# A decoder layer on eight cores: q and output projections folded into the cross-attention memory

## What was changed

With A = w_q K^T (scaled in the exp) and VW = V w_o, per head, the scores of a unit are h A and the attention's output is p VW, so that q and the output projection are not computed for the prompt. Pass 0 makes `AT` and `VW` (2 MB each in bf16) and stores them to DRAM; pass 1 loads them. The sample tokens still use w_q and w_o. Scores are now made per 128 tokens with the tokens on the partitions; the softmax takes its row maximum, and the normalised weights are transposed for the second product. The arena's offsets now come from a plan made ahead of the build.

```diff
-              w_q_v, s_wq = load_w("w_q", w_q_d, 8, D)
+              if has_s:
+                  w_q_v, s_wq = load_w("w_q", w_q_d, 8, D)
...
-              for t_i, us in tiles:
-                  c0, n = tcols(us)
-                  if us[0] == 8:
-                      sample_tail()
-                  for j in range(8):
...
-                      pairs = [(w_q_v[:, k, j * 128:(j + 1) * 128], Av[:, k, c0:c0 + n]) for k in range(8)]
...
+              if has_s:
+                  sample_tail()
...
               free_conv()
+              if ps_i == 0:
+                  w_qt_v, s_wqt = load_w("w_qt", w_qt_d, 8, D)
+              else:
+                  AR.alloc("AT", 8 * D * 2)
...
+                  AR.alloc("VW", 8 * D * 2)
...
+                  P.dma("sp", lambda e: e.dma_start(out=ATv, in_=at_d.rearrange("p (k m) -> p k m", k=8)),
+                        writes=[x for y in s_AT for x in y], extra=keep_toks)
+                  P.dma("sp", lambda e: e.dma_start(out=VWv, in_=vw_d.rearrange("p (i d) -> p i d", i=8)),
+                        writes=[x for y in s_VW for x in y], extra=keep_toks)
               w_o_v, s_wo = load_w("w_o", w_o_d, 8, D)
...
+                  for wi in range(2):
+                      for mc in range(2):
+                          kv_turn(wi, mc)
...
+                  for k in range(8):
+                      for hp in range(2):
...
+                                      ins = e.matmul(out=psf(bi)[:, hh * 256:hh * 256 + 256],
+                                                     lhsT=w_qt_v[:, 2 * h + dc, k * 128:(k + 1) * 128],
+                                                     rhs=kvtv[:, 0, 2 * h + dc, :], start=(dc == 0), stop=(dc == 1))
...
+                              pairs = [(kvtv[:, 1, 2 * h + dc, mc * 128:(mc + 1) * 128],
+                                        w_o_v[:, 2 * h + dc, n2 * 512:(n2 + 1) * 512]) for dc in range(2)]
...
+                  keep_toks.append(P.dma("sp", lambda e: e.dma_start(out=at_d.rearrange("p (k m) -> p k m", k=8), in_=ATv),
+                                         reads=[x for y in s_AT for x in y]))
...
+              NB = 3
...
+              def att_scores(u):
+                  i = u % NB
+                  c0, n = ucols(u)
+                  for hp in range(2):
+                      bi, bs = bank()
+                      pairs = [(Av[:, k, c0:c0 + n], ATv[:, k, hp * 512:(hp + 1) * 512]) for k in range(8)]
+                      mm_group(psf(bi), pairs, [s_A[f][u] for f in range(8)] + [s_AT[k][hp] for k in range(8)], bs)
...
+                      dve(lambda e, bi=bi, mx=mx: e.tensor_reduce(
+                          out=mx, in_=psf(bi).rearrange("p (h m) -> p h m", h=2), axis=AX.X, op=ALU.max),
+                          [bs], [s_mx[i][hp]])
+                      dve(lambda e, mx=mx, nm=nm: e.tensor_scalar(out=nm, in0=mx, scalar1=-0.0625, scalar2=None,
+                                                                  op0=ALU.mult), [s_mx[i][hp]], [s_mx[i][hp]])
+                      for hh in range(2):
+                          h = 2 * hp + hh
+                          act(lambda e, bi=bi, hh=hh, h=h: e.activation(
+                              out=pev[:, i, h, :], in_=psf(bi)[:, hh * 256:hh * 256 + 256], func=AF.Exp, scale=0.0625,
+                              bias=smv[:, i, 1, h:h + 1], accum_out=smv[:, i, 2, h:h + 1]),
+                              [bs, s_mx[i][hp]], [s_pe[i][h], s_sum[i][h]])
+
+              def att_norm(u):
+                  i = u % NB
+                  dve(lambda e: e.reciprocal(out=smv[:, i, 3, :], in_=smv[:, i, 2, :]), s_sum[i], [s_rc[i]])
+                  for h in range(4):
+                      dve(lambda e, h=h: e.tensor_scalar(out=pev[:, i, h, :], in0=pev[:, i, h, :],
+                                                         scalar1=smv[:, i, 3, h:h + 1], scalar2=None, op0=ALU.mult),
+                          [s_pe[i][h], s_rc[i]], [s_pe[i][h]])
+
+              def att_turn(u):
...
+                          ins = e.transpose(out=pb[:, f, :], in_=pev[:, i, f // 2, (f % 2) * 128:(f % 2) * 128 + 128],
+                                            identity=idb)
...
+                  dve(lambda e: e.tensor_copy(out=pTv[:, i, :, :], in_=pb), [bs], [s_pT[i]])
+
+              pn3 = ProjNorm(C_GFFN, Bv, s_B, hsv, s_hs)
+
+              def att_out(u):
+                  i = u % NB
+                  pn3.unit(u, [pTv[:, i, f, :] for f in range(8)], [s_pT[i]] + [x for y in s_VW for x in y], VWv, s_VW[7][1])
+
+              for u in range(8 + 2):
+                  if u < 8:
+                      att_scores(u)
+                  if 1 <= u < 9:
+                      att_norm(u - 1)
+                      att_turn(u - 1)
+                  if u >= 2:
+                      att_out(u - 2)
```

More of the change, by code:

```diff
@@ L132, with __init__ @@
 class Arena:
-    def __init__(self, ap, nbytes):
+    def __init__(self, ap, nbytes, plan=None):
         self.ap = ap
         self.nbytes = nbytes
+        self.plan = plan
         self.live = {}
         self.dead = []
-        self.peak = 0
+        self.spans = []
+        self.clock = 0
     def alloc(self, name, nbytes):
         assert name not in self.live, name
[L143 to L158, removed]
-        inherit = {}
[L160 to L165, removed]
+        size = (nbytes + 63) // 64 * 64
+        n = len(self.spans)
+        off = self.plan[n] if self.plan is not None else 0
+        self.clock += 1
+        self.spans.append([size, self.clock, None, name])
+        inherit = {}
+        if self.plan is not None:
+            for (o, sz, toks) in self.dead:
+                if o < off + size and off < o + sz:
+                    _merge(inherit, toks)
+            self.dead = [(o, sz, t) for (o, sz, t) in self.dead if not (o >= off and o + sz <= off + size)]
+        self.live[name] = dict(off=off, size=size, req=nbytes, slots=[], inherit=inherit, n=n)
         return name
@@ L185, in free @@
         r = self.live.pop(name)
+        self.clock += 1
+        self.spans[r["n"]][2] = self.clock
         toks = dict(r["inherit"])
@@ L190, in free, with place @@
         self.dead.append((r["off"], r["size"], toks))
+def place(spans, nbytes):
+    end = 1 + max(max(f, l or 0) for _, f, l, _ in spans)
+    life = [(sz, f, l if l is not None else end) for sz, f, l, _ in spans]
+    rng = np.random.RandomState(7)
+    best = None
+    for trial in range(400):
+        w = [(l - f) ** 0.5 * sz for sz, f, l in life] if trial % 2 else [float(sz) for sz, f, l in life]
+        if trial > 1:
+            w = [x * (0.5 + r) for x, r in zip(w, rng.rand(len(w)))]
+        off = [None] * len(life)
+        peak = 0
+        for i in sorted(range(len(life)), key=lambda i: (life[i][2] != end, -w[i])):
+            sz, f, l = life[i]
+            busy = sorted((off[j], off[j] + life[j][0]) for j in range(len(life))
+                          if off[j] is not None and life[j][1] < l and f < life[j][2])
+            pos = 0
+            for a, b in busy:
+                if a - pos >= sz:
+                    break
+                pos = max(pos, b)
+            off[i] = pos
+            peak = max(peak, pos + sz)
+        if best is None or peak < best[0]:
+            best = (peak, off)
+        if peak <= nbytes:
+            return off
+    raise RuntimeError("arena of %d needs %d" % (nbytes, best[0]))
 class _Stop(Exception):
@@ L197, in build_program, with _build @@
 def build_program(limit=None):
+    return _build(_build(None, limit), limit)
+def _build(plan, limit=None):
     nc = bass.Bass("TRN2", target_bir_lowering=False)
@@ L226, in build_program @@
     w_o_d = din("w_o", [D, D])
+    w_qt_d = din("w_qt", [D, D])
+    at_d = nc.dram_tensor("at_keep", [128, 8 * D], BF16, kind="Internal").ap()
+    vw_d = nc.dram_tensor("vw_keep", [128, 8 * D], BF16, kind="Internal").ap()
     w_g_d = din("w_gate", [D, DFF])
@@ L248, in build_program @@
         sems = {k: es.enter_context(nc.semaphore(k)) for k in P.sem_keys()}
-        AR = Arena(arena_t[:], ARENA_BYTES)
+        AR = Arena(arena_t[:], ARENA_BYTES, plan)
         bank_slots = [Slot(excl=True) for _ in range(8)]
@@ L291, in build_program @@
         AR.alloc("B", 8 * 1040 * 2)
-        AR.alloc("KT", 8 * 256 * 2)
-        AR.alloc("V", 2 * D * 2)
         AR.alloc("gth", 4 * 32 * 2)
@@ L307, in build_program @@
         Bv = AR.view("B", BF16, "p (f t) -> p f t", f=8)
-        KTv = AR.view("KT", BF16, "p (f m) -> p f m", f=8)
-        Vv = AR.view("V", BF16, "p (c d) -> p c d", c=2)
         gthv = AR.view("gth", BF16, "p (c t) -> p c t", c=4)
@@ L321, in build_program @@
         s_B = [[AR.slot("B") for _ in range(9)] for _ in range(8)]
-        s_KT = [AR.slot("KT") for _ in range(8)]
-        s_V = [AR.slot("V") for _ in range(2)]
         s_gth = AR.slot("gth")
@@ L477, in build_program @@
         out_toks = []
+        keep_toks = []
         def load_x_unit(ps_i, u):
@@ L980, in one_pass @@
```

(175 more changed lines are left out.)

## The program it belongs to

```python
def mem_kv(mem, g_mem, w_k, w_v):
    m = rmsnorm(mem, g_mem)
    k = (m @ w_k).reshape(B, 256, 4, 256)
    v = (m @ w_v).reshape(B, 256, 4, 256)
    return k, v

def cross_attn(h, k, v, w_q, w_o):
    q = (h @ w_q).reshape(B, L, 4, 256)
    s = jnp.einsum('blhd,bmhd->bhlm', q, k) / math.sqrt(256)
    p = jax.nn.softmax(s, axis=-1)
    o = jnp.einsum('bhlm,bmhd->blhd', p, v).reshape(B, L, 1024)
    return o @ w_o

x = x + cross_attn(rmsnorm(x, g_attn), mk, mv, w_q, w_o)
h = rmsnorm(x, g_ffn)
x = x + (jax.nn.silu(h @ w_gate) * (h @ w_up)) @ w_down
```

## The kernel as it stood

| | before |
|---|---|
| median of 3 runs | 1170.15 us (1169.37 to 1264.01) |
| the profiled execution | 1166.86 us, span of its slowest core 1165.3 us |
| TensorE busy | 1016.3 us, 87% of the span |
| VectorE, ScalarE busy | 568.6 us (49%), 436.2 us (37%) |
| chain that ended last, by engine | PE 76%, DVE 7%, DMA 6%, ACT 6%, issue 4% |
| granted TensorE clock, by core | 0.945 to 0.951 of full speed |

### One profiled run, no edit

One profiled execution on the slowest core, in us unless ns is written; L12 is line 12 of the kernel. 1 busy time (PEld: TensorE's weight loads), 2 busy tenths in 40 slices (PEclk: granted clock), 3 DMA queues, 4 the chain that ended last, 5 costly groups with the idle time before them and its releaser, 6 DMA issues.

```text
span 1165.3 us, 18373 instructions; the slowest of 8 cores (1162.2 to 1165.3 us)
## 1 busy us (share of the span) xinstructions
PE 1016.3 (87%) x5904; PEld 525.8 (45%) x5904; DVE 568.6 (49%) x1083; ACT 436.2 (37%) x816; POOL 69.0 (6%) x92
## 2 busy tenths in 40 slices
PE   1796998967989999999993499997998999999993
PEld 1345774424444444444441246763444444444441
DVE  4554437410454646566345686345254345245347
ACT  6422358234763231423216621476375111110115
POOL 1000000000301111110000000001000000000000
PEclk9997999977999999999997799998998999999997
DMA  9604207651799999895175304031980065254103
GB/s 240 111 1 73 36 3 123 94 103 36 142 157 129 131 151 142 135 138 72 29 109 178 112 1 74 2 53 24 159 130 1 10 100 73 38 82 61 22 1 147
DMA packets 62094, 99.63 MB, mean 85 GB/s; under 512 B 2760, under 2 KB 33608, under 8 KB 61973
## 3 DMA queue, kind: packets, MB, share of 16 engines
q0 software_dynamic: 54608, 74.65, 44.1%
q1 hardware_dynamic: 7397, 23.82, 6.3%
HBM read 162.40 MB, written 12.12 MB: 150 GB/s over the span
## 4 chain that ended last, share of the span: by engine, by line
PE 76%; DVE 7%; DMA 6%; ACT 6%; issue 4%; POOL 0%; DVEq 0%; ACTq 0%; SPq 0%; POOLq 0%
PE ps L273 74%; DMA arena<-w_in 4%; DMA y<-arena 2%; DVE arena L491 2%; ACT arena L380 1%; ACT arena L393 1%; PE ps L407 1%; DVE arena L430 1%; DVE arena L1104 1%; PE ps L1131 1%; ACT L1344 1%; DVE arena L1346 1%; DVE arena L667 1%; ACT L382 0%; DMA arena<-x 0%
## 5 line engine op out<-in xcount | busy, mean ns | idle before, releaser
L273 PE MATMUL ps<-arena 128*128 128x512 bf16 (+2 forms) x5304 | 960.9, 339 | 32.1 <-ACT arena L830 10.7
L273 PEld LDWEIGHTS ps<-arena 128*128 128x128 bf16 x5304 | 479.1, 98 | 497.5 <-issue 86.9
L430 DVE TENSOR_TENSOR arena<-arena,ps 128x512 f32<-128x512 f32 (+1 forms) x272 | 182.3, 685 | 65.4 <-PE ps L273 53.6
L1346 DVE TENSOR_TENSOR arena<-ps,arena 128x512 bf16<-128x512 f32 (+1 forms) x110 | 63.1, 587 | 225.4 <-PE ps L273 160.1
L1344 ACT ACTIVATE arena<-ps 128x512 f32<-128x512 f32 (+1 forms) x110 | 55.3, 514 | 252.2 <-PE ps L273 249.4
L407 PE MATMUL ps<-arena 128*128 128x128 bf16 (+1 forms) x424 | 38.9, 247 | 87.7 <-ACT arena L393 82.5
L380 ACT ACTIVATE arena<-arena 128x1024 bf16<-128x1024 f32 (+1 forms) x70 | 73.5, 1050 | 54.9 <-DVE arena L430 51.9
L412 DVE TENSOR_TENSOR arena<-ps,arena 128x1024 bf16<-128x1024 bf16 (+1 forms) x53 | 60.9, 1166 | 45.9 <-PE ps L407 45.9
L407 PEld LDWEIGHTS ps<-arena 128*128 128x128 bf16 (+1 forms) x424 | 31.1, 112 | 100.7 <-issue 96.5
L1104 DVE SCALAR_TENSOR_TENSOR arena<-arena,ps 128x256 f32<-128x256 bf16 x128 | 53.9, 421 | 12.7 <-DVE arena L1104 0.9
L393 ACT ACTIVATE arena<-arena 128x1024 bf16<-128x1024 f32 (+1 forms) x53 | 59.5, 1134 | 1.3 <-issue 1.0
(11 more groups left out here) (95 smaller groups left out, 404.8 us busy)
## 6 DMA issues: line engine op xcount, KB each, us to landing
arena<-x SPq DMA_DIRECT2D x16, 512.0 KB, 6.5
arena<-ck POOLq DMA_DIRECT2D x16, 512.0 KB, 12.2
arena<-cv POOLq DMA_DIRECT2D x16, 512.0 KB, 8.4
arena<-w_gate POOLq DMA_DIRECT2D x8, 1024.0 KB, 15.2
arena<-w_up POOLq DMA_DIRECT2D x8, 1024.0 KB, 20.7
arena<-w_down POOLq DMA_DIRECT2D x8, 1024.0 KB, 18.1
y<-arena SPq DMA_DIRECT2D x16, 512.0 KB, 2.8
arena<-w_in POOLq DMA_DIRECT2D x6, 1024.0 KB, 25.4
```

Of the source, the lines that this page charges most:

```text
L273: ins = e.matmul(out=out_ap, lhsT=l, rhs=r, start=(i == 0), stop=(i == n - 1))
L430: dve(lambda e, xs_=xs_, pv=pv: e.tensor_tensor(out=xs_, in0=xs_, in1=pv, op=ALU.add), [bs, s_X[u]], [s_X[u]])
L1346: dve(lambda e, bu=bu, i=i, j=j, c0=c0, n=n: e.tensor_tensor(out=intv[:, j, c0:c0 + n], in0=psf(bu)[:, 0:n], in1=fsgv[:, i, 0:n], op=ALU.m ...
```

## Expected

The prediction took the kernel to be bound by TensorE where the change acts. It summed 10 (pass 0 with folding) + 2 (pass 1 attention) + 17 (load wait) = 29 us, so about 1199 us, range 1176 to 1222.

## Measured

Run time went up by 4.2%.

The changed kernel took 1220.14 us (median of 10 runs) beside 1170.07 us of the kernel before; the ratio is 1.0425, 95% interval [1.0404, 1.0446], so about 50 us slower. In some executions of any of these kernels the cores of a die show a lower granted clock and the time is some per cent longer; the ratios leave these out. The profiled execution took 1219.04 us, its slowest core (5) spans 1217.4 us.

A forecast was written before the change was run, and what follows sets the result against it.

The forecast's parts named there:

- the two mechanisms: TensorE standing still behind VectorE's queue in attention, 13 us a pass, and waiting 17 us for folded keys in pass 1.
- The wait ahead of the transposes: Attention, both passes: TensorE stands still 1.9 us in seven units, 13 us a pass, plus 1 to 2 for restarting slowly.
- Attention with the q stage in pass 1: Pass 1: TensorE's 12 us saving is lost to waits and slow restarts, so attention saves nothing: plus 2 us.
- Folding: Pass 0, making the folded arrays: costs about 8 us of half matmuls, full matmuls and transposes, less half matmuls saved.
- The q stage: The q projection, 28.9 us in the chain of waits and 128 matmuls, is removed in each pass.
- The wait for the load of the folded keys: Pass 1: keys from DRAM, queued behind a store, with no q stage to cover them; wait of 17 us.
- The other side: VectorE keeps pace and keys arrive at once: 12 us kept in pass 1, 4 in pass 0, 1154 us.

## Review

### Why the prediction was right, and where its terms were off

The main cause of the slowdown is the order in which VectorE's queue holds the softmax: for each of the 16 units of 128 tokens (8 in each of two passes) TensorE waited 2.4 to 3.0 us, ahead of the transposes of its softmax weights, for VectorE's scalings by 1/sum that could have run earlier, 42.2 us in all on the slowest core. With the scalings of unit u-1 merely queued ahead of the row maxima of unit u, the kernel fell from 1.0425 to 1.0049 of the kernel before. The second cause is the load of the folded keys in pass 1, for which TensorE stood still for 12.5 us; with the load moved ahead alone the kernel took 1.0269 of the kernel before, with both edits 0.993.

The prediction said about 1199 us (1176 to 1222), slower by over 2% the likeliest. It was 1220: the direction and the two mechanisms were right, and the time lies in the range, but near its end. That it lies inside owes something to luck: the terms for attention and for the q stage were 25 us too small together, the one for the load 4.5 too large. Point by point:

- The wait ahead of the transposes was put at 1.9 us in seven units a pass, 13 us. Mechanism right, term too small: it was 2.4 to 3.0 us in eight, 42.2 us for both passes where 26 were forecast. The maximum was sized right (0.69 us). The reciprocal and the four scalings were put at about 1.0 and took 1.17 (898.92 to 900.09 us). Left out were the negation of the maximum, behind which the reciprocal started 0.22 us after the maximum's end (898.70 to 898.92), the 0.24 us until the transposes started, and the eighth wait: the last unit's scalings stand behind VectorE's 1.22 us for the norm of an earlier unit (926.14 us), and its transposes began only at 928.67. Exchanging the order did not remove this wait of 2.9 to 3.0 us a pass.
- Attention with the q stage in pass 1 was forecast to add 2 us to the time but for the load. It added 12 (109.7 us against 85.3, less the load's 12.5); in pass 0 the attention stretch grew by 40.5 us where 31 (the 28.9 of q and 2) had been forecast. This is the step that failed most, 20 us over both passes. Of it 16 is the wait above. The rest fits the lower clock behind the standstills: with the scalings queued first the same matmuls were busy for 5.7 us less.
- Folding, the work of making the two arrays in pass 0, was put at 8 us; it took 7.8, and 9.3 with both edits.
- The q stage was taken to give back its full 28.9 us in pass 0. It gave back 23.4: VectorE's convolution of the sample tokens had run beside the q matmuls (209.20 to 215.50 us, beside matmuls that ran from 207.95 to 236.65), and after the change it stands on the chain by itself (eight pieces of 0.59 to 0.69 us from 212.78 to 219.0 us). The rest of the stage, the mixer's tail for the 16 sample tokens, grew from 35.4 to 40.7 us, though its own q matmuls of 16 columns were gone.
- The wait for the load of the folded keys was put at 17 us, from 5.4 us for 1,024 KB and with contention; the load landed in 9.9 us, and the wait was 12.5.
- The other side (both waits absent, 12 us kept in pass 1 and 4 in pass 0, 1154 us) was tested by the two edits together: 1165.07 us, 0.993 of the kernel before, with 8.3 us kept in pass 1 and 4.5 lost in pass 0. Of the 52.1 us between the two spans 3.5 arise before the change acts; 1.7 of them are the first weight load, and the rest is not explained.

The trace shows VectorE working its queue in order: the reciprocal and scalings of unit u-1, whose inputs had been there for microseconds, started only behind the negation of unit u's maximum (898.92 us behind 898.81). The Trainium skill ("TensorE: Matmul & The Clock Gate", "Architectural detail: the array is 16× 32×32, not 1× 128×128") says that the queues of VectorE and ScalarE are strictly first in, first out, and the trace agrees.

The row maximum took 0.69 us for 512 columns of PSUM, the same as the copy of 1,024 bf16 columns out of PSUM (0.69), and its place in the queue mattered more than its length. With the second maximum of each unit computed twice, 11 us more of VectorE's work, TensorE's idle time ahead of the transposes grew by 10.2 us in the order of the change, and by 3.2 with the scalings queued first and the load moved ahead. The Trainium skill ("VectorE: DVE Perf Modes", "Rules for kernel authors") calls such a reduction on the hot path the slowest of VectorE's operations and advises to consider restructuring the code; here an exchange of the order gave 44 of the 50 us back.

### What to carry to other kernels

When a pipeline over units is written as "scores of u, then normalise u-1, then transposes of u-1", look at each engine's queue by itself: work that is ready must not stand behind work that needs what another engine has only just made. VectorE's busy share of 50% tells nothing of this; the idle row of the consumer and one timeline of one period do. And a stage that is taken out takes its cover away too: ask what ran beside it (here a stretch of VectorE's) and what it could have covered (here a load of 2 MB), and start that work earlier by as much.

### What the runs showed of the hardware

The cost of short waits is not in proportion. With waits of 2.4 to 3.0 us ahead of each unit's transposes, TensorE's clock was granted in full in the later stretches of attention in pass 1. With the second row maximum of each unit computed twice, the waits were 0.6 us longer on average. On core 4, the slowest, the mean granted clock then fell to between 0.66 and 0.84 of 2.4 GHz in most stretches of 10 us, a mix of the two levels of 1.2 and 2.4 GHz. The 10.2 us of added idle time became 24 us of added time; 13.4 of them are longer matmuls (946.3 us busy on core 5 against 932.9). The stretches of 10 us of attention in pass 1 of the kernel after, for comparison (busy us and instructions of PE, PEld, DVE, ACT, POOL, then the granted clock, DMA share, GB/s):

```profile
850.60:860.00 9.40, 9.05 (x32) 3.55 (x32) 2.81 (x7) 2.93 (x12) 0.00 (x0) 0.78 1.02 234
860.00:870.00 10.00, 5.35 (x34) 2.99 (x35) 5.20 (x18) 3.20 (x14) 0.00 (x0) 0.92 1.13 168
...
900.00:910.00 10.00, 7.96 (x48) 3.93 (x48) 5.54 (x13) 4.24 (x14) 0.00 (x0) 1.00 0.01 2
```

The kernel of the change itself shows a clock below full only here and there behind the waits: 32 matmuls took 7.98 or 7.99 us once in each pass, instead of 6.92. With the doubled maximum they took 9.29 us on core 4. The Trainium skill ("TensorE: Matmul & The Clock Gate", "A second HAM failure mode") tells of a kernel that idled briefly between groups of matmuls often enough for the clock to go up and down, and the trace of the doubled maximum agrees. In that same program core 1 waited for the same 52.6 us and kept a mean clock of 0.937 (1223.6 us) where core 4 had 0.918 (1247.9 us). Why stays open.
